# Own keys of dilation 16 folded into the masks of the dilation-4 units, and a square moved from ScalarE to GpSimd, in the attention of a hybrid decoder layer on 8 cores

**Trace summary.** The page is one execution under the profiler, slowest core; times in us unless marked ns, Lnnn a source line. Parts: engine busy times, 40 slices in busy tenths (PEclk is TensorE's granted clock), DMA queues, the critical chain, the costliest instruction groups (busy, mean ns, idle before and its releaser), DMA issues.

```text
span 2090.5 us, 36379 instructions; the slowest of 8 cores (2069.6 to 2090.5 us)
## 1 busy us (share of the span) xinstructions
PE 1961.7 (94%) x13820; PEld 1196.6 (57%) x13820; DVE 888.1 (42%) x1332; ACT 507.8 (24%) x952; POOL 343.1 (16%) x341
## 2 busy tenths in 40 slices
PE   5979999999799999988899999999999999999997
PEld 2444444444346454557766666666666666666666
DVE  5166265256568331346544232333323242423236
ACT  3213320235533100459711201011010102010114
POOL 0000241103414110118566100000000000000000
PEclk9989999999899999999999999999999999999999
DMA  8987556865755987519666756445361717272404
GB/s 230 214 210 240 168 146 125 143 131 129 147 114 91 164 127 144 113 53 250 184 133 152 118 85 95 68 78 84 50 110 28 108 30 121 41 122 41 81 21 164
DMA packets 102984, 253.60 MB, mean 121 GB/s; under 512 B 41904, under 2 KB 49984, under 8 KB 94864
## 3 DMA queue, kind: packets, MB, share of 16 engines
q0 software_dynamic: 29040, 136.39, 41.5%
q1 hardware_dynamic: 73488, 114.84, 17.5%
q10 hardware_dynamic: 288, 0.05, 0.0%
HBM read 349.01 MB, written 38.63 MB: 185 GB/s over the span
## 4 chain that ended last, share of the span: by engine, by line
PE 73%; DMA 8%; DVE 7%; ACT 4%; issue 4%; POOL 2%; SPq 2%; DVEq 0%; ACTq 0%; POOLq 0%
PE ps L1053 22%; PE ps L1077 22%; PE ps L626 9%; PE ps L634 8%; PE ps L1017 5%; PE ps L963 3%; DMA Wt_n<-wflat 2%; DMA xc_n<-xo 2%; DMA v_own<-koutx_k 1%; DVE lan_p L1565 1%; DVE prod_t L1463 1%; DVE s_c L1467 1%; POOL rBp_p L1403 1%; DMA vscr<-vt_p 1%; DVE qst_t L1532 1%
## 5 line engine op out<-in xcount | busy, mean ns | idle before, releaser
L1077 PE MATMUL ps<-HT_m,wd_m 128*128 128x348 bf16 (+3 forms) x3072 | 453.7, 310 | 0.3 <-ACT HT_m L1359 0.3
L1053 PE MATMUL ps<-A_n,wu_m 128*128 128x348 bf16 (+1 forms) x3072 | 452.9, 310 | 0.0
L1053 PEld LDWEIGHTS ps<-A_n,wu_m 128*128 128x128 bf16 x3072 | 300.2, 98 | 151.2
L1077 PEld LDWEIGHTS ps<-HT_m,wd_m 128*128 128x128 bf16 x3072 | 299.9, 98 | 151.6 <-issue 0.6
L626 PE MATMUL ps<-A_n,Wt_n 128*128 128x348 bf16 (+4 forms) x1536 | 276.6, 340 | 26.6 <-ACT koutx_k L1190 9.5
L1765 DVE TENSOR_TENSOR x1T_o<-x1T_o,ps 128x348 f32<-128x348 f32 (+3 forms) x384 | 196.1, 515 | 238.0 <-PE ps L1077 238.0
L1359 ACT ACTIVATE HT_m<-rl_o 128x348 bf16<-128x348 f32 (+1 forms) x192 | 94.2, 492 | 744.1 <-DVE rl_o L1745 744.1
L1745 DVE SCALAR_TENSOR_TENSOR rl_o<-ps,rBo_n 128x348 f32<-128x348 f32 (+1 forms) x192 | 99.4, 519 | 350.3 <-PE ps L1053 344.3
L626 PEld LDWEIGHTS ps<-A_n,Wt_n 128*128 128x128 bf16 x1536 | 152.1, 101 | 136.4 <-issue 37.1
L634 PE MATMUL ps<-Wt_n,A_n 128*128 128x512 bf16 x912 | 206.6, 385 | 7.9 <-DMA Wt_n<-wflat 4.4
L634 PEld LDWEIGHTS ps<-Wt_n,A_n 128*128 128x128 bf16 x912 | 88.6, 99 | 113.6 <-issue 15.4
(11 more groups left out here) (319 smaller groups left out, 1916.0 us busy)
## 6 DMA issues: line engine op xcount, KB each, us to landing
wu_m<-wu_flat POOLq DMA_DIRECT2D x16, 2048.0 KB, 17.6
wd_m<-w_down POOLq DMA_DIRECT2D x16, 2048.0 KB, 27.6
Wt_n<-wflat POOLq DMA_DIRECT2D x26, 1024.0 KB, 16.9
xc_n<-xT SPq DMA_DIRECT2D x28, 512.0 KB, 5.5
xs_x<-xT SPq DMA_DIRECT2D x17, 512.0 KB, 9.3
xt_x<-xr POOLq DMA_DIRECT2D x11, 768.0 KB, 13.5
xres_o<-xo SPq DMA_DIRECT2D x16, 520.0 KB, 5.9
wo_o<-wo_flat POOLq DMA_DIRECT2D x8, 1024.0 KB, 10.9
```

The lines of the kernel that those rows point to most:

```text
L1053: ins = e.o.matmul(ps[:, 0:n], lhsT=ub[:, kc, fc * 128:(fc + 1) * 128], rhs=A[:, kc, c0:c0 + n], start=kc == 0, stop=kc == 15)
L1077: ins = e.o.matmul(ps[:, 0:n], lhsT=wd[g % 2][:, fc, dc * 128:(dc + 1) * 128], rhs=HT[g % 2][:, fc, c0:c0 + n], start=f8 == 0, stop=f8 == 7)
```

**Timings so far.**

- time, median of 3 runs: 2083.98 us
- profiled execution: its time, its slowest core's span: 2092.16 us, 2090.5 us
- spans of the 8 cores: 2069.6 to 2090.5 us
- TensorE busy: 1961.7 us (94%)
- VectorE busy: 888.1 us (42%)
- ScalarE busy: 507.8 us (24%)
- GpSimd busy: 343.1 us (16%)
- mean granted TensorE clock of the cores: 0.974 to 0.978
- attention stage on the slowest core: from about 937 to 1036 us of the span

**Task.**

```python
DILATED_CONFIGS = ((128, 1), (512, 4), (2048, 16))
# Each query t attends to t - j*dil, j = 0..SUB_WINDOW (t - j*dil >= 0), ALiBi penalty.
    s = jnp.einsum('bnqhe,bnkhe->bnhqk', qb, kb,
                   preferred_element_type=jnp.float32) * (E ** -0.5)
    dist = qi - ki + ATT_BLOCK
    valid = (dist >= 0)[None] & (dist <= SUB_WINDOW)[None] & (key_idx >= 0)
    bias = -slopes[:, None, None] * (dil * dist).astype(jnp.float32)[None]
    s = jnp.where(valid[None, :, None], s + bias[None, None], -jnp.inf)
    lse = jax.nn.logsumexp(s, axis=-1)
    p = jnp.exp(s - lse[..., None])
    o = jnp.einsum('bnhqk,bnkhe->bnqhe', p.astype(v.dtype), vb)
...
def combine_dilations(outs, lses):
    w = jax.nn.softmax(jnp.stack(lses, 0), axis=0)
    return jnp.einsum('gbth,gbthe->bthe', w.astype(outs[0].dtype), jnp.stack(outs, 0))
...
    att_part = rmsnorm(att_o.reshape(B, T, ATT_WIDTH), att_out_norm_w).astype(x.dtype)
```

**Modification.** The own keys of dilation 16 no longer have units of their own. Own keys with a distance divisible by 16 are among the keys of the dilation-4 units with a distance divisible by 4, so the mask of those units gets the sum of both weights, for each of its four blocks of 128 columns where before two blocks were used twice. A head then has ten units, its values fill 37 tiles in place of 45, the mask constant is 832 columns a head in place of 704, and the second half begins at unit 3 in place of 4. The square of a head's output moves from ScalarE to GpSimd, after its mask of unit 5, and for the last head behind the units. Two loads of the output weights move from the starts of heads 3 and 5 to the start and the middle of head 7. The load of the masks is issued later, during the linear attention, at another address.

```diff
--- before.py
+++ after.py
@@ -52,17 +52,17 @@
     local = [dict(di=0, b=b) for b in range(4)]
     strided = [dict(di=1, r=r, hf=r // 2) for r in range(4)]
     coarse = [dict(di=2, hf=hf) for hf in range(2)]
-    own = [dict(di=3, hf=hf) for hf in range(2)]
-    return strided[0:2] + coarse[0:1] + own[0:1] + local + strided[2:4] + coarse[1:2] + own[1:2]
+
+    return strided[0:2] + coarse[0:1] + local + strided[2:4] + coarse[1:2]
 
 
 ABANKS = attn_banks()
 NB = len(ABANKS)
-FIRST_OF_HALF = {0: 0, 4: 1}
+FIRST_OF_HALF = {0: 0, 3: 1}
 LAG = 5
 NPT = 10
-NVG = 45
-AMW = 704
+NVG = 37
+AMW = 832
 FIN_POOL = (9, 11, 14)
 
 
...
@@ -748,16 +747,11 @@
             r, qv = b["r"], q[:, b["r"] * 256:b["r"] * 256 + 256].rearrange("p (a g j) -> p a g j", a=4, g=2)
             for c0, kt0, g in ((0, 1536, 0), (128, 2048, 0), (256, 2048, 1), (384, 2560, 1)):
                 ins = e.o.matmul(ps[:, c0:c0 + 128].rearrange("p (a j) -> p a j", a=4), lhsT=k[:, kt0 + r:kt0 + r + 509:4], rhs=qv[:, :, g, :], start=True, stop=True)
-        elif b["di"] == 2:
+        else:
             for n in range(8):
                 res = 2 * b["hf"] + n // 4 + 4 * (n % 4)
                 c0 = 512 * b["hf"] + n * 64
                 ins = e.o.matmul(ps[:, n * 64:(n + 1) * 64], lhsT=k[:, res:res + 2033:16], rhs=q[:, c0:c0 + 64], start=True, stop=True)
-        else:
-            qv = q[:].rearrange("p (r c b j) -> p r b c j", r=4, c=2, b=2)
-            for n in range(4):
-                r, bb = 2 * b["hf"] + n // 2, n % 2
-                ins = e.o.matmul(ps[:, n * 128:(n + 1) * 128].rearrange("p (c j) -> p c j", c=2), lhsT=k[:, 2048 + r + 4 * bb:3072:8], rhs=qv[:, r, bb], start=True, stop=True)
         ins.then_inc(*S["full"].hit("aS", h, i))
 
     def pe_values(e, h, i):
@@ -773,7 +767,7 @@
             Pv = P[:].rearrange("p (g s j) -> p s g j", g=4, s=16)
             for hf in range(2):
                 N, D = (PS.f32(x, h, hf)[:, :].rearrange("p (s b g j) -> p s b g j", s=8, b=4, g=2)[:, :, bb] for x in ("aN", "aD"))
-                sl, first = slice(8 * hf, 8 * hf + 8), (i, hf) == (4, 1)
+                sl, first = slice(8 * hf, 8 * hf + 8), (i, hf) == (3, 1)
                 e.o.matmul(N, lhsT=v[:, 2 * bb + 1, :], rhs=Pv[:, sl, 1:3, :], start=first, stop=False)
                 e.o.matmul(N[:, :, 0, :], lhsT=v[:, 2 * bb, :], rhs=Pv[:, sl, 0, :], start=False, stop=False)
                 e.o.matmul(N[:, :, 1, :], lhsT=v[:, 2 * bb + 2, :], rhs=Pv[:, sl, 3, :], start=False, stop=bb == 3 and hf == 0)
@@ -795,20 +789,12 @@
             e.o.matmul(D, lhsT=onesb[:], rhs=Pv[:, :, 1:3, :], start=first, stop=False)
             e.o.matmul(D[:, :, 0, :], lhsT=valid[:, 0:128], rhs=Pv[:, :, 0, :], start=False, stop=False)
             ins = e.o.matmul(D[:, :, 1, :], lhsT=onesb[:], rhs=Pv[:, :, 3, :], start=False, stop=False)
-        elif b["di"] == 2:
+        else:
             hf = b["hf"]
             for n in range(8):
                 res = 2 * hf + n // 4 + 4 * (n % 4)
-                e.o.matmul(PS.f32("aN", h, hf)[:, n * 64:(n + 1) * 64], lhsT=v[:, 21 + res, :], rhs=P[:, n * 64:(n + 1) * 64], start=False, stop=False)
-            ins = e.o.matmul(PS.f32("aD", h, hf)[:, :], lhsT=valid[:, 128:256], rhs=P[:], start=False, stop=False)
-        else:
-            hf = b["hf"]
-            N, D = (PS.f32(x, h, hf)[:, :].rearrange("p (r c b j) -> p r b c j", r=2, c=2, b=2) for x in ("aN", "aD"))
-            Pv = P[:].rearrange("p (r b c j) -> p r b c j", r=2, b=2, c=2)
-            for n in range(4):
-                e.o.matmul(N[:, n // 2, n % 2], lhsT=v[:, 37 + 2 * hf + n // 2 + 4 * (n % 2), :], rhs=Pv[:, n // 2, n % 2], start=False, stop=n == 3 and hf == 1)
-            for rr in range(2):
-                ins = e.o.matmul(D[:, rr], lhsT=onesb[:], rhs=Pv[:, rr], start=False, stop=rr == 1 and hf == 1)
+                e.o.matmul(PS.f32("aN", h, hf)[:, n * 64:(n + 1) * 64], lhsT=v[:, 21 + res, :], rhs=P[:, n * 64:(n + 1) * 64], start=False, stop=n == 7 and hf == 1)
+            ins = e.o.matmul(PS.f32("aD", h, hf)[:, :], lhsT=valid[:, 128:256], rhs=P[:], start=False, stop=hf == 1)
         ins.then_inc(*S["full"].hit("aO", h, i))
 
     def pe_att_ssq(e):
@@ -1114,19 +1100,6 @@
         e.wait_ge(*S["aln"].at(h, hf))
         e.o.activation(out=r, in_=r, func=AF.Exp, scale=-1.0).then_inc(*S["arec"].hit(h, hf))
 
-    def act_square(e, h):
-        e.wait_ge(*S["attf"].at(h, 1))
-        if h == 0:
-            e.wait_ge(*S["gt"].at(3, 1, 2))
-            e.wait_ge(*S["ekm"].at(3))
-            e.o.activation(out=ssatt[:, 0:1024], in_=attf[:], func=AF.Square).then_inc(*S["asq"].hit(h))
-            return
-        if h >= 3:
-            e.wait_ge(*S["ssatt"].at(h - 2))
-        else:
-            e.wait_ge(*S["full"].at("hn", 3, 2))
-        e.o.activation(out=sqb[h % 2][:, 0:1024], in_=attf[:], func=AF.Square).then_inc(*S["asq"].hit(h))
-
     def act_norm_squares(e, h):
         for vh in range(2):
             e.wait_ge(*S["oh"].at(h, 7))
@@ -1319,10 +1292,8 @@
             if u < 8 * NB:
                 h, i = u // NB, u % NB
                 act_exp(e, h, i)
-                if h and i in (0, 4):
+                if h and i in (1, 4):
                     act_recip(e, h - 1, i // 4)
-                if h and i == 6:
-                    act_square(e, h - 1)
 
     def act_attn_finish(e):
         e.wait_ge(*S["ssatt"].at(7))
@@ -1380,7 +1351,6 @@
             act_step(e, st)
         act_recip(e, 7, 0)
         act_recip(e, 7, 1)
-        act_square(e, 7)
         act_attn_finish(e)
         act_wout(e)
         act_mlp(e)
@@ -1424,7 +1394,7 @@
         e.wait_ge(*S["et"].at(h, i))
         if u >= NPT:
             e.wait_ge(*S["full"].at("aO", (u - NPT) // NB, (u - NPT) % NB))
-        m0, reps, w = ((0, 2, 256), (256, 2, 256), (512, 8, 64), (576, 4, 128))[b["di"]]
+        m0, reps, w = ((0, 2, 256), (256, 1, 512), (768, 8, 64))[b["di"]]
         m0 += h * AMW
         exps = et[u // 2 % 4] if i % 2 else PS.f32("aS", h, i)
         e.o.tensor_mul(out=ptl[u % NPT][:].rearrange("p (a b) -> p a b", a=reps), in0=exps[:, :].rearrange("p (a b) -> p a b", a=reps),
@@ -1689,11 +1659,11 @@
                 h, i = u // NB, u % NB
                 if i % 2 == 0:
                     attn_mask(e, h, i, "ptd")
-                if h and i in (0, 4):
+                if h and i in (1, 4):
                     dve_quot(e, h - 1, i // 4)
                 if h and i == 6:
                     att_row(e, h - 1)
-                if h >= 2 and i == 10:
+                if h >= 2 and i == 8:
                     dve_ssatt(e, h - 1)
 
     def attn_scale(e, h):
@@ -1792,6 +1762,19 @@
         dve_mlp(e)
 
 
+
+    def pool_square(e, h):
+        e.wait_ge(*S["attf"].at(h, 1))
+        if h == 0:
+            e.wait_ge(*S["gt"].at(3, 1, 2))
+            e.wait_ge(*S["ekm"].at(3))
+            e.o.tensor_mul(out=ssatt[:, 0:1024], in0=attf[:], in1=attf[:]).then_inc(*S["asq"].hit(h))
+            return
+        if h >= 3:
+            e.wait_ge(*S["ssatt"].at(h - 2))
+        else:
+            e.wait_ge(*S["full"].at("hn", 3, 2))
+        e.o.tensor_mul(out=sqb[h % 2][:, 0:1024], in0=attf[:], in1=attf[:]).then_inc(*S["asq"].hit(h))
 
     def pool_wl(e, b):
         if b >= 2:
@@ -1909,12 +1892,14 @@
             u, = k
             if u == 0:
                 e.wait_ge(*S["d_c2"].at("last"))
-            if u in (3 * NB, 5 * NB):
-                pool_wo(e, u // (2 * NB) - 1)
+            if u in (7 * NB, 7 * NB + 5):
+                pool_wo(e, u % 2)
             if u < 8 * NB:
                 h, i = u // NB, u % NB
                 if i % 2:
                     attn_mask(e, h, i, "ptp")
+                if h and i == 5:
+                    pool_square(e, h - 1)
 
     def pool_wo(e, cb):
         if cb < 2:
@@ -1977,6 +1962,7 @@
         e.o.memset(glrT[1][:], 1.0).then_inc(*S["glr1"].hit())
         for st in STEPS:
             pool_step(e, st)
+        pool_square(e, 7)
         pool_wout(e)
         pool_mlp(e)
         loads_done(e, ["d_wgl", "d_w0a", "d_w0b", "d_w1a", "d_w1b", "d_xt0", "d_xt1", "d_xt2", "d_Kt0", "d_Kt1", "d_Kt2", "d_Vt0", "d_Vt1", "d_Vt2",
@@ -1999,7 +1985,6 @@
         for j in range(3):
             e.o.dma_start(out=v[:, 9 + 4 * j:13 + 4 * j, :], in_=s[1536 + 512 * j:2048 + 512 * j, :].rearrange("(p r) n -> p r n", r=4)).then_inc(*sem.hit(h))
         e.o.dma_start(out=v[:, 21:37, :], in_=s[0:2048, :].rearrange("(p r) n -> p r n", r=16)).then_inc(*sem.hit(h))
-        e.o.dma_start(out=v[:, 37:45, :], in_=s[2048:3072, :].rearrange("(p r) n -> p r n", r=8)).then_inc(*sem.hit(h))
 
     def sp_s0(e, h):
         if h >= 2:
@@ -2091,11 +2076,11 @@
             e.wait_ge(*S["d_kT"].at(1))
             for h in (6, 7):
                 e.wait_ge(*S[f"d_q{h % 2}"].at(h))
-            for dst, src in ((amask, amask_d), (valid, valid_d)):
-                e.o.dma_start(out=dst[:], in_=src).then_inc(*S["d_c2"].hit("last"))
```

(19 more changed lines are left out.)

**Outcome.** About level: a run takes 0.41% less time than it did.

The kernel takes 2076.57 us against 2087.24 us in the same set of runs: the ratio is 0.9959, with a 95% interval of 0.9944 to 0.9975.

The account below looks back on a forecast made before the run. The prediction took ScalarE to bound attention at about 10.8 us a head, then GpSimd: 2.2 us for eight heads, 17.6 us, less a last square 1.3 us longer, net 16.5, giving 2067.5 us, 8 in 10 between 2058 and 2076.

Parts of the forecast that it names:

- ScalarE bounds the stage at about 10.8 us a head; a head takes 11.8: Attention stage before the change: ScalarE, busy 10.6 to 11.1 of 12 us, sets the pace, GpSimd and transfers close behind.
- The units take 2.2 us a head off ScalarE, with the square: ScalarE in each head: two exponentials of 0.59 us and the square of 1.06 us go, 2.2 us together.
- The bound moves to GpSimd, 9.4 us of work, 9.6 us a head: Attention after the change: GpSimd, five masks at 1.4 plus the 2.4 us square, sets the pace; ScalarE at 8.6.
- 2.2 us for eight heads, the first head or so gains less: Whole attention stage: 17.6 us gained over eight heads, less in the first, which overlaps other work.
- The last square is 1.3 us longer on GpSimd: End of the attention stage: the last head's square stands there and takes 1.3 us longer on GpSimd.
- The strongest other side: Attention: slower square delays GpSimd's masks and values, TensorE stalls; whole gain and 5 us more lost, 2089 us; slower 0.02.

**Why the prediction had the direction right and the size too large.**

The main cause of the measured outcome: the change is three changes. The weight loads' move and the ten units save time, the square on GpSimd gives back what the units save. From the kernel before, attention and output projection take 8.7 us less with the weight loads moved (216.2 to 207.5, of which 0.9 is a lower clock in the projection of the profile before), 6.0 less again with ten units (201.5), and 6.6 more with the square on GpSimd (208.1). With only the two loads of output weights moved from heads 3 and 5 to the last head, the kernel before took 0.9949 of its time (0.9925 to 0.9972), as much gain as the whole change has (0.9959, 0.9944 to 0.9975). Units and weight loads without the square gave 0.9938 (0.9898 to 0.9979). The square alone made the kernel before slower, 1.0037 (1.0020 to 1.0053).

**"ScalarE bounds the stage at about 10.8 us a head; a head takes 11.8."** This step failed first, and it hid the largest part. The forecast had the transfers "close behind" ScalarE, but read the busy shares as one engine's pace. With the weight loads out of the way and nothing else changed, four heads took 40.0 us, 10.0 a head, with ScalarE busy 11.5 of 12 us: that is ScalarE's pace. Its instructions of a head, by their own times, add up to 10.6 us (twelve exponentials of 0.59, two reciprocals of 1.23, a square of 1.06); back to back they start earlier than the one before them ends, as exponentials at 961.00, 961.47, 961.99 and 962.47 us on core 7 of the kernel before, so the pace is shorter than the sum. What the kernel before took above it, 7.0 of 47.0 us in heads 3 to 6, was waiting for transfers, the heads' keys above all: in the profile before, one head's keys landed 16.79 us after their issue, and TensorE stood still for 8.16 us. In the chain of work that ended last, such late keys stand on 28 of 32 cores of the four kernels with the loads in heads 3 and 5, and on none of 48 of the kernels with the loads in the last head. The spread over the cores, 45.3 to 50.7 us there against 37.6 to 38.2 after, was the sign. The forecast named the two weight loads in one clause, as leaving for quieter queues, and gave them no term of their own in the sum; they were worth 7.0 us in heads 3 to 6 with twelve units, 6.8 with ten (42.2 to 35.4) and 6.0 with the square on GpSimd (43.8 to 37.8). In the last head, with the square on ScalarE, they cost nothing (12.4 and 12.3 us), as the clause had it.

**"The units take 2.2 us a head off ScalarE, with the square."** The square has no part in the gain. The two exponentials fewer are worth 1.15 us a head where ScalarE is the fullest engine (40.0 against 35.4 us for four heads), 0.58 us for each, near the 0.59 in the rows.

**"The bound moves to GpSimd, 9.4 us of work, 9.6 us a head."** Near in size, and the busy shares agree with the mechanism: four heads took 37.8 us, 9.45 each, with GpSimd busy 10.9 to 11.4 of 12 us. But it was counted as a gain. With the square left on ScalarE four heads took 35.4 us, 8.85 each, because ScalarE after the cut in units had room for it. The move traded 1.06 us on an engine that could carry them for 2.2 to 2.4 us on one that then could not.

**"2.2 us for eight heads, the first head or so gains less."** This is the term of the sum that failed. Only heads 3 to 6 gained: 9.2 us for four, 2.3 each, and that this is near 2.2 is luck: 7.0 of the 9.2 are the weight loads, and from ScalarE's own pace of 10.0 to 9.45 is 0.55 us a head. Heads 0 to 2 went from 38.2 to 36.7 us although they have six units fewer, 1.5 us in place of nearly the 6.6 that three heads at 2.2 give. The norms of the linear attention lie at fixed unit numbers up to unit 22, which is now in head 2 and no longer in head 1. Taking four products of it off GpSimd, 7.8 us of work, shortened the three heads by 1.2 us only, so GpSimd does not bound them. Which chain does is open. The sum as written also does not come out: 17.6 less 1.3 is 16.3 and not 16.5, with nothing taken off for the first head.

**"The last square is 1.3 us longer on GpSimd."** Right as a term and too little for the end. The output projection grew by 1.1 us, near the 1.3 of the forecast (117.0 to 118.1 us with the square moved), since TensorE waits there for the last square: its matmul of the sum of squares begins 6.87 us into the projection in place of 5.89, and at full clock TensorE stands for 0.82 us ahead of it. But the last head grew as well, from 12.3 to 15.5 us, which nothing in the sum held. Three things show there. These are GpSimd's and VectorE's timelines in the last head of the changed kernel, core 7: start, duration, line, tiles.

```profile
1011.67 0.59 POOL L1912 DMA_DIRECT2D wo_o<-wo_flat  x1
1012.29 1.17 POOL L1400 TENSOR_TENSOR ptl_a<-et_a,amask_a 128x512 bf16<-128x512 f32 x1
1013.41 1.89 POOL L1777 TENSOR_TENSOR sqb_n<-attf_a 128x1024 bf16<-128x1024 f32 x1
1015.26 2.26 POOL L1400 TENSOR_TENSOR ptlx_b<-et_a,amask_a 128x512 bf16<-128x512 f32 x2
```

```profile
1012.13 0.69 DVE L1400 TENSOR_TENSOR ptlx_b<-ps,amask_a 128x512 bf16<-128x512 f32 x1
1012.74 5.33 DVE L1417 TENSOR_SCALAR AT_n<-attf_a,nw_c 128x1024 bf16<-128x1024 f32 x1
1017.99 0.68 DVE L1400 TENSOR_TENSOR ptlx_b<-ps,amask_a 128x512 bf16<-128x512 f32 x1
```

GpSimd works without a gap from 1012.29 to 1017.52. VectorE's row of the head's output, which takes 0.75 us in the other heads from 2 on, starts at 1012.74 and ends at 1018.07, 0.55 us behind GpSimd's last instruction. All eight cores show it. In the kernel with the row moved earlier its 5.88 us end 0.56 us behind GpSimd's last instruction before a gap, and with the square left on ScalarE the row of this head took 1.85 us and ended 0.59 us behind the one mask beside it. The Trainium skill, page "SBUF — State Buffer", section "SBUF: two separate sides", says that VectorE in a two-port mode and GpSimd take their shared ports as "an **exclusive lock**, not a bandwidth split". With that rule the trace agrees in that most of the 5.33 us is a wait; that it lasts over four instructions of GpSimd, and not only to the end of the first, is what the trace shows. Without the weight loads in the last head GpSimd has a gap ahead of its mask, the row takes 0.74 us, and that head 14.4 us in place of 15.5. So the long row, with the two issues in that head, is worth 1.1 us; about 2 us more (12.4 against 14.4) come with the square on GpSimd whether or not the row is long. Last, TensorE was busy only 2.87 of the 6 us ahead of the projection, and the granted clock was 0.50 in its first 4 us on this core, so the 1.2 GHz level. Two other cores with as little work there, 2.85 and 2.86 us, kept 1.00.

```profile
1014.10:1020.10 6.00, 2.87 (x43) 2.43 (x41) 6.00 (x4) 1.60 (x3) 3.42 (x3) 0.81 1.04 230
1020.10:1024.10 4.00, 4.00 (x17) 2.06 (x15) 2.41 (x3) 1.23 (x2) 0.68 (x1) 0.50 0.97 186
```

A fall to 0.82 to 0.85 cost nothing that shows, 118.1 us for the projection with it and without: TensorE's wait for the last square is then 0.17 us in place of 0.82, so the slower matmuls fill it. With 0.50 and a full clock behind it, on two cores of the kernel without the gate's product, the projection took 119.2 us, so about 1 us more. In all four kernels with the square on ScalarE, the one before among them, every core had 1.00 in those 4 us.

**The strongest other side, "the slower square holds the masks and eats the whole gain".** The slower square does cost, but 6.6 us and not 21.5, and no run shows that the half which begins a unit earlier stalls TensorE. This side had a chance of 2 in 100 for the sign and no term in the sum. Of the 6.6 us, 2.4 lie in heads 3 to 6, where the forecast had counted GpSimd's pace already, 1.1 in the projection, which it had at 1.3, and 3.2 in the last head, where it had nothing. Put together, with the changed kernel run again on a second chip against the profile before: heads 0 to 2 gained 5.1 us less than 6.6, the last head lost 2.5 us in place of gaining 2.2, heads 3 to 6 gained 0.4 more than 8.8, and the projection lost 0.2 in place of 1.3, as in the profile before its clock was lower on four cores. That is 8.0 us in place of 16.3.

What stays open is how well these prices hold between whole times. Against the profile before, the sums of stage and projection are 7.4 us less with the units alone, 2.9 more with the square alone, 2.8 less with units and square, and 5.1 less with the row moved earlier. The medians of the runs that the ratios are made of, beside 2081.6 us for the kernel before, were 3.5 less, 7.2 more, 1.4 more and 1.2 less, so each is about 4 us worse than its sum. On the second chip, where the kernel before took 2085.9 us, the sums say 8.1 less for the changed kernel run again there, 14.7 for units and loads, 8.7 for the loads alone and 9.2 without the gate's product, and the runs 6.7, 14.9, 9.1 and 9.9. So the prices agree with the runs within 1.4 us on the second chip. On the first they do so only between the changed kernels: the kernel before was about 4 us faster there than its profile lets expect, and as there is no trace of it from that chip, why is not known.

**What to carry to other kernels.**

When one stretch takes quite different times on cores that do the same work, look for transfers before you count an engine's busy share: ScalarE was 10.6 to 11.1 of 12 us busy here, and its own pace was 10.0 us a head where a head took 11.8. A large load issued in a stage that streams its operands is a change of its own and needs its own term; so does each part of a change that comes as a bundle. Before work is moved off an engine that another part of the same change relieves, sum both engines after that relief: the square fitted on ScalarE at 8.85 us a head, and made it 9.45 on GpSimd.

**What the runs showed of the hardware that was not expected.**

A VectorE instruction of 0.75 us took 5.33 us, and 5.88 in the kernel with the row moved earlier, and each time it ended 0.55 or 0.56 us behind the last of several GpSimd instructions that ran back to back, as if VectorE got no turn between them; in the second case the row began during GpSimd's issue of a DMA, at 1015.38 us on core 3 with the issue at 1014.86 to 1015.45. In the usual heads the same pair of engines cost each other less than 1 us at a time: the square took 1.9 us where VectorE did nothing else and 2.4 beside it, VectorE's sum of squares 1.21 and 2.04 us.

Two loads of 1,024 KB on GpSimd's queue, far off in time from their use, cost 6 to 7 us in a stage whose DMA engines were busy 80% to 96%. Behind one of them, 768 KB of keys on another queue landed after 16.79 us, where the median is 6.3 to 7.7 us when these loads lie elsewhere. These are the DMA queues of that core, core 7 of the kernel before, ahead of the weight load's packets and while they ran (GpSimd's queue is q0, SyncE's q1: packets, MB, share of 16 engines), from 984 to 990, from 990 to 996 and from 991 to 996 us:

```profile
q1 hardware_dynamic: 993, 1.78, 97.0%
...
q0 software_dynamic: 102, 0.84, 86.5%
q1 hardware_dynamic: 146, 0.35, 16.3%
...
q0 software_dynamic: 89, 0.73, 90.5%
q1 hardware_dynamic: 93, 0.12, 7.9%
```

So the weight load took 86.5% of the DMA engines' time while the keys were on their way, and SyncE's queue moved 0.35 MB in 6 us in place of 1.78. A packet of GpSimd's queue held 8.2 KB on average (0.84 MB in 102), one of SyncE's 2.4 KB (0.35 in 146). The Trainium skill, page "DMA: Bandwidth & Descriptors", section "Queues, rings and completion order", says that a DMA engine takes turns between its queues packet by packet. With that the rows agree: 89 packets of one queue and 93 of the other from 991 to 996 us, and the queue with the larger packets got the larger part. No run here changed the size of the packets, so this reason is not shown.
